# One hybrid attention and Fourier layer on eight cores: how the query and key builds leave PSUM

**Profile.** How to read it: one execution, slowest core, us unless ns; L and a number is a source line. 1 busy time by engine, 2 the same in 40 slices (tenths; PEclk the granted TensorE clock), 3 DMA queues, 4 the chain that set the end, 5 groups by cost and what they waited for, 6 DMA issues and landing times.

```text
span 933.3 us, 17866 instructions; the slowest of 8 cores (924.5 to 933.3 us)
## 1 busy us (share of the span) xinstructions
PE 861.8 (92%) x6367; PEld 434.6 (47%) x6367; DVE 329.8 (35%) x558; ACT 445.3 (48%) x669; POOL 187.0 (20%) x206
## 2 busy tenths in 40 slices
PE   0668879799999999999999999999999999999997
PEld 0333333465565555555444444444444444444443
DVE  0226566974334455546252332111112222121112
ACT  3047656899999999999632111111111111111111
POOL 3044321100000233322352110012321000000322
PEclk9979999999999999999999999999999999999999
DMA  8993833584642182152897989577231654410232
GB/s 176 194 251 86 168 83 55 115 142 112 99 71 92 37 169 92 66 118 91 136 249 139 146 132 159 80 105 166 91 135 46 91 78 58 65 27 1 91 136 90
DMA packets 71956, 103.53 MB, mean 111 GB/s; under 512 B 20272, under 2 KB 49456, under 8 KB 71744
## 3 DMA queue, kind: packets, MB, share of 16 engines
q0 software_dynamic: 37792, 46.47, 34.7%
q1 hardware_dynamic: 34080, 55.93, 20.2%
HBM read 125.58 MB, written 16.78 MB: 153 GB/s over the span
## 4 chain that ended last, share of the span: by engine, by line
PE 79%; DMA 7%; DVE 5%; issue 4%; POOL 2%; ACT 2%; SPq 1%; DVEq 0%; POOLq 0%; ACTq 0%
PE ps L853 16%; PE ps L838 15%; PE ps L833 15%; PE ps L662 11%; PE ps L686 7%; PE ps L553 5%; DMA win<-w_in 4%; PE ps L752 3%; DMA h2T<-p7xw 2%; PE ps L721 1%; PE ps L745 1%; DMA QT<-Rq 1%; PE ps L620 1%; ACT junk L875 1%; POOL Rq L1405 1%
## 5 line engine op out<-in xcount | busy, mean ns | idle before, releaser
L969 ACT ACTIVATE PT<-ps 128x1024 bf16<-128x1024 f32 x230 | 228.1, 1035 | 8.7 <-PE ps L662 4.8
L838 PE MATMUL ps<-h2T,wst 128*128 128x512 bf16 x704 | 166.3, 379 | 0.5 <-DVE act L1319 0.5
L833 PE MATMUL ps<-h2T,wst 128*128 128x512 bf16 x704 | 166.3, 379 | 0.0
L662 PE MATMUL ps<-QT,KT 96*128 96x512 bf16 x512 | 161.7, 379 | 2.3 <-ACT PT L969 1.5
L981 ACT ACTIVATE sg<-ps 128x512 f32<-128x512 f32 x88 | 52.5, 597 | 232.1 <-PE ps L833 232.0
L853 PE MATMUL ps<-wd,act 128*128 128x512 bf16 x704 | 152.3, 379 | 0.0
L1319 DVE TENSOR_TENSOR act<-sg,ps 128x512 bf16<-128x512 f32 x88 | 60.5, 688 | 219.5 <-PE ps L838 219.2
L686 PEld LDWEIGHTS ps<-Vt,PT 128*128 128x128 bf16 x1840 | 84.3, 97 | 61.2 <-issue 15.0
L838 PEld LDWEIGHTS ps<-h2T,wst 128*128 128x128 bf16 x704 | 68.8, 98 | 83.8 <-issue 1.0
L853 PEld LDWEIGHTS ps<-wd,act 128*128 128x128 bf16 x704 | 68.9, 98 | 83.1
L833 PEld LDWEIGHTS ps<-h2T,wst 128*128 128x128 bf16 x704 | 68.8, 98 | 82.9 <-issue 0.4
(11 more groups left out here) (177 smaller groups left out, 769.7 us busy)
## 6 DMA issues: line engine op xcount, KB each, us to landing
wst<-w_gate POOLq DMA_DIRECT2D x10, 1024.0 KB, 12.8
wst<-w_up POOLq DMA_DIRECT2D x10, 1024.0 KB, 17.7
xst<-x SPq DMA_DIRECT2D x16, 512.0 KB, 8.6
wring<-w_ada POOLq DMA_DIRECT2D x4, 2048.0 KB, 20.5
p7x<-x SPq DMA_DIRECT2D x16, 512.0 KB, 4.9
x1s<-p7x SPq DMA_DIRECT2D x16, 512.0 KB, 3.2
p7x<-x1s SPq DMA_DIRECT2D x16, 512.0 KB, 4.1
out<-p7x SPq DMA_DIRECT2D x15, 512.0 KB, 2.9
```

The source lines that it names most:

```text
L662: s = e.matmul(pb(n % 5), lhsT=k_of(h, n % 18), rhs=QTl[tq][0:96, h, :], start=True, stop=True)
L833: m = e.matmul(pb(6), lhsT=wst[k % 2][0][:, kc, fi * 128:(fi + 1) * 128], rhs=h2T[tok // 512][:, kc, :], start=kc == 0, stop=kc == 7)
L838: m = e.matmul(pb(7), lhsT=wst[k % 2][1][:, kc, fi * 128:(fi + 1) * 128], rhs=h2T[tok // 512][:, kc, :], start=kc == 0, stop=kc == 7)
L969: e.activation(out=pt_of(m)[:], in_=psum[:, n0 % 5:n0 % 5 + k, :].rearrange("p a b -> p (a b)"), func=AF.Exp).then_inc(a_exp, 1)
```

**Starting point.**

| what | before |
|---|---|
| median of 3 runs (lowest to highest) | 933.5 us (933.2 to 935.77) |
| the profiled execution's own time | 934.85 us |
| its span, the slowest core (all cores) | 933.3 us (924.5 to 933.3) |
| PE busy over the span | 861.8 us (92%) |
| ACT busy, DVE busy | 445.3 us (48%), 329.8 us (35%) |
| PE busy in 60 to 160 us | 85.4 us of 100 |
| DMA that spreads the key rotary rows (KT<-krs), issue to landing | min 3.0, median 5.6, max 7.8 us |
| DMA that spreads the query rotary rows (QT<-Rq), issue to landing | min 2.0, median 4.7, max 8.0 us |

**Computes.**

```python
h_lat = modulate(rms_norm(x, g_pre_mix), sh_m, sc_m)          # (2048, 1024)
u_f, q_a, kv_a, kr_raw = split(h_lat @ w_in, [512, 768, 896])  # 512, 256, 128, 32 columns
h_ctx = modulate(rms_norm(ctx, g_pre_mix), csh_m, csc_m)       # (256, 1024)
kv_a_c, kr_c = split(h_ctx @ w_in[:, 768:], [128])
# keys and values, 8 heads of 64 + 64; the rotary key (32) is shared by the heads
kn_l, v_l = mla_keys_values(kv_a, g_kv_a, w_kv_b);  kr_l = axial_rope(kr_raw, row, col)
kn_c, v_c = mla_keys_values(kv_a_c, g_kv_a, w_kv_b)
# queries, 8 heads of 64 + 32
qn_l, qr_l = mla_queries(q_a, g_q_a, w_q_b);        qr_l = axial_rope(qr_l, row, col)
s = (qn_l . k_nope + qr_l . k_rope) * 96 ** -0.5               # per head, 2048 x 2304
attn = softmax(s) @ v
y = concat(fourier_mix(u_f, w_fourier), attn) @ w_out
x = x + gt_m * rms_norm(y, g_post_mix)
x = x + gt_f * rms_norm(swiglu(modulate(rms_norm(x, g_pre_ffn), sh_f, sc_f)), g_post_ffn)
```

**Modification.** Before, ACT and DVE each copied one half (64 rows) of every build to its head's tile. Now one engine copies all 128 rows to the even head's tile (ACT the even builds, DVE the odd ones), and when the four builds of a block are out, SyncE issues one DMA that moves partitions 64 to 127 of the even heads' tiles to partitions 0 to 63 of the odd heads' tiles. The rotary rows of the even heads lie on partitions that this DMA reads, so they are written only when it has landed; SyncE waits for that. The key spread therefore is issued at the event of the block's last key build, no longer at "Nk". krs has two buffers instead of one, in unused partitions of the first query tile; GpSimd waits for the spread before the last one, and VectorE's write of the context rows waits for two spreads instead of three. The last key builds also wait for GpSimd's read of kr1 and kr2, which share their addresses.

```diff
--- before.py
+++ after.py
@@ -266,7 +266,7 @@
     KTc = T("KTc", [128, 8, C], BF16, R0 + 32 * KB)
     kr1 = T("kr1", [128, 512], F32, R0 + 24 * KB)
     kr2 = T("kr2", [128, 512], F32, R0 + 26 * KB)
-    krs = T("krs", [128, 512], BF16, R0 + 28 * KB)
+    krs = [T("krs%d" % i, [128, 512], BF16, R2 + (1 + 2 * i) * KB) for i in range(2)]
     h2T = [T("h2T%d" % i, [128, 8, 512], BF16, (R2 + 16 * KB, R0 + 8 * KB, R0 + 16 * KB, R0 + 24 * KB)[i]) for i in range(4)]
     wsc = T("wsc", [128, 8, 1024], BF16, R0 + 16 * KB)
     wsh = T("wsh", [128, 8, 1024], BF16, R0)
@@ -402,9 +402,8 @@
     def k_of(h, kt):
         return KTl[kt // 4][0:96, h, (kt % 4) * 128:(kt % 4 + 1) * 128] if kt < 16 else KTc[0:96, h, (kt - 16) * 128:(kt - 15) * 128]
 
-    def kdst(g, h):
-
-        return KTc[0:64, h, :] if g == CTX else KTl[LAT[g]][0:64, h, :]
+    def ktile(g):
+        return KTc if g == CTX else KTl[LAT[g]]
 
     def vtile(g, j):
         return 16 + j if g == CTX else 4 * LAT[g] + j
@@ -443,6 +442,7 @@
 
     l_cvec, l_ident, l_small, l_win, l_winu, l_sc, l_sh, l_wq, l_csc, l_wout, l_wf, l_wdn, l_kr, l_rq = [
         sem(n) for n in ("l_cvec", "l_ident", "l_small", "l_win", "l_winu", "l_sc", "l_sh", "l_wq", "l_csc", "l_wout", "l_wf", "l_wdn", "l_kr", "l_rq")]
+    l_qs, l_ks = sem("l_qs"), sem("l_ks")
     l_x = [sem("l_x%d" % i) for i in range(5)]
     l_rope = [sem("l_rope%d" % i) for i in range(2)]
     l_wa = [sem("l_wa%d" % i) for i in range(2)]
@@ -532,11 +532,9 @@
             elif kind == "br":
                 e.wait_ge(v_br, 4 * LAT[g] + 2 * old[2] + old[3] + 1)
             elif kind == "bq":
-                e.wait_ge(a_bq, 4 * LAT[g] + old[2] + 1)
-                e.wait_ge(v_bq, 4 * LAT[g] + old[2] + 1)
+                e.wait_ge(v_bq if old[2] % 2 else a_bq, 2 * LAT[g] + old[2] // 2 + 1)
             elif kind == "bk":
-                e.wait_ge(a_bk, 4 * g + old[2] + 1)
-                e.wait_ge(v_bk, 4 * g + old[2] + 1)
+                e.wait_ge(v_bk if old[2] % 2 else a_bk, 2 * g + old[2] // 2 + 1)
             elif kind == "bv":
                 e.wait_ge(v_bv if old[2] % 2 else a_bv, VEVEN[g] + old[2] // 2 + 1)
 
@@ -640,8 +638,8 @@
             if m == 0:
                 released(last[0])
                 released(last[1])
-                e.wait_ge(a_bk, 16)
-                e.wait_ge(v_bk, 16)
+                e.wait_ge(a_bk, 8)
+                e.wait_ge(v_bk, 8)
                 e.wait_ge(l_kr, 64)
             if m == 1:
                 e.wait_ge(v_qn, 8)
@@ -652,12 +650,12 @@
                 n = n0 + j
                 h, tq = UNITS[n // 18]
                 if n == 12:
-                    e.wait_ge(a_bk, 20)
-                    e.wait_ge(v_bk, 20)
+                    e.wait_ge(a_bk, 10)
+                    e.wait_ge(v_bk, 10)
                     e.wait_ge(l_kr, 80)
                 if n % 144 == 0:
-                    e.wait_ge(a_bq, 4 * (tq + 1))
-                    e.wait_ge(v_bq, 4 * (tq + 1))
+                    e.wait_ge(a_bq, 2 * (tq + 1))
+                    e.wait_ge(v_bq, 2 * (tq + 1))
                     e.wait_ge(l_rq, 64 * (tq + 1))
                 s = e.matmul(pb(n % 5), lhsT=k_of(h, n % 18), rhs=QTl[tq][0:96, h, :], start=True, stop=True)
             s.then_inc(p_s, 1)
@@ -675,8 +673,8 @@
                 e.wait_ge(a_u, 8)
                 e.wait_ge(v_u, 8)
                 e.wait_ge(v_br, 16)
-                e.wait_ge(a_bq, 16)
-                e.wait_ge(v_bq, 16)
+                e.wait_ge(a_bq, 8)
+                e.wait_ge(v_bq, 8)
             if n == 12:
                 e.wait_ge(a_bv, 9)
                 e.wait_ge(v_bv, 9)
@@ -921,14 +919,16 @@
                 g, c = LAT[ev[1]], ev[2]
                 e.wait_ge(p_u, 4 * g + c + 1)
                 e.activation(out=UT[:, c, g * 512:(g + 1) * 512], in_=pb(bank[ev]), func=AF.Copy).then_inc(a_u, 1)
-            elif kind == "bq":
+            elif kind == "bq" and ev[2] % 2 == 0:
                 g, pr = LAT[ev[1]], ev[2]
                 e.wait_ge(p_bq, 4 * g + pr + 1)
-                e.activation(out=QTl[g][0:64, 2 * pr, :], in_=pb(bank[ev], 512, 0, 64), func=AF.Copy).then_inc(a_bq, 1)
-            elif kind == "bk":
+                e.activation(out=QTl[g][:, 2 * pr, :], in_=pb(bank[ev]), func=AF.Copy).then_inc(a_bq, 1)
+            elif kind == "bk" and ev[2] % 2 == 0:
                 g, pr = ev[1:]
                 e.wait_ge(p_bk, 4 * g + pr + 1)
-                e.activation(out=kdst(g, 2 * pr + 1), in_=pb(bank[ev], ntok(g), 64, 128), func=AF.Copy).then_inc(a_bk, 1)
+                if g == 4:
+                    e.wait_ge(g_kr, 4)
+                e.activation(out=ktile(g)[:, 2 * pr, :], in_=pb(bank[ev], ntok(g)), func=AF.Copy).then_inc(a_bk, 1)
             elif kind == "bv" and ev[2] % 2 == 0:
                 g, j = ev[1:]
                 e.wait_ge(p_bv, TILE0[g] + j + 1)
@@ -1058,8 +1058,8 @@
                     e.scalar_tensor_tensor(out=kr1[96:128, :], in0=pb(b, 512, 64, 96), scalar=biasc[64:96, 7, 0:1], in1=ropet[g % 2][64:96, 0, :], op0=ALU.add, op1=ALU.mult)
                     e.scalar_tensor_tensor(out=kr2[96:128, :], in0=pb(b, 512, 96, 128), scalar=biasc[96:128, 7, 0:1], in1=ropet[g % 2][96:128, 1, :], op0=ALU.add, op1=ALU.mult).then_inc(v_kr, 1)
                 else:
-                    e.wait_ge(l_kr, 48)
-                    e.tensor_scalar(out=krs[96:128, 0:C], in0=pb(b, C, 64, 96), scalar1=biasc[64:96, 7, 1:2], scalar2=None, op0=ALU.add).then_inc(v_kr, 1)
+                    e.wait_ge(l_kr, 32)
+                    e.tensor_scalar(out=krs[1][96:128, 0:C], in0=pb(b, C, 64, 96), scalar1=biasc[64:96, 7, 1:2], scalar2=None, op0=ALU.add).then_inc(v_kr, 1)
             elif kind == "Nq":
                 g = LAT[ev[1]]
                 e.wait_ge(a_qrs, g + 1)
@@ -1086,14 +1086,16 @@
                 if n and v == 0:
                     e.wait_ge(g_rq, n)
                 e.tensor_tensor(out=(rq2 if v else rq1)[:], in0=pb(bank[ev]), in1=ropet[g % 2][:, v, :], op=ALU.mult).then_inc(v_br, 1)
-            elif kind == "bq":
+            elif kind == "bq" and ev[2] % 2:
                 g, pr = LAT[ev[1]], ev[2]
                 e.wait_ge(p_bq, 4 * g + pr + 1)
-                e.tensor_copy(out=QTl[g][0:64, 2 * pr + 1, :], in_=pb(bank[ev], 512, 64, 128)).then_inc(v_bq, 1)
-            elif kind == "bk":
+                e.tensor_copy(out=QTl[g][:, 2 * pr, :], in_=pb(bank[ev])).then_inc(v_bq, 1)
+            elif kind == "bk" and ev[2] % 2:
                 g, pr = ev[1:]
                 e.wait_ge(p_bk, 4 * g + pr + 1)
-                e.tensor_copy(out=kdst(g, 2 * pr), in_=pb(bank[ev], ntok(g), 0, 64)).then_inc(v_bk, 1)
+                if g == 4:
+                    e.wait_ge(g_kr, 4)
+                e.tensor_copy(out=ktile(g)[:, 2 * pr, :], in_=pb(bank[ev], ntok(g))).then_inc(v_bk, 1)
             elif kind == "bv" and ev[2] % 2:
                 g, j = ev[1:]
                 e.wait_ge(p_bv, TILE0[g] + j + 1)
@@ -1385,8 +1387,8 @@
             elif kind == "kr" and ev[1] != CTX:
                 g = LAT[ev[1]]
                 e.wait_ge(v_kr, ev[1] + 1)
-                if g:
-                    e.wait_ge(l_kr, 16 * ev[1])
+                if g >= 2:
+                    e.wait_ge(l_kr, 16 * (ev[1] - 1))
                 e.wait_ge(g_xs, nxs)
                 e.wait_ge(g_wpc, 8)
                 if g:
@@ -1394,7 +1396,7 @@
                     if nrq:
                         e.wait_ge(g_rq, nrq)
                     e.wait_ge(g_vones, 1)
-                e.tensor_tensor(out=krs[96:128, :], in0=kr1[96:128, :], in1=kr2[96:128, :], op=ALU.add).then_inc(g_kr, 1)
+                e.tensor_tensor(out=krs[ev[1] % 2][96:128, :], in0=kr1[96:128, :], in1=kr2[96:128, :], op=ALU.add).then_inc(g_kr, 1)
                 e.wait_ge(g_kr, g + 1)
             elif kind == "br" and ev[3] == 1:
                 g, gr = LAT[ev[1]], ev[2]
@@ -1525,18 +1527,26 @@
             kind = ev[0]
             if kind == "t" and 8 <= ev[1] + 5 < 18:
                 load_x(ev[1] + 5)
-            elif kind == "Nk":
+            elif kind == "bk" and ev[2] == 3:
                 g = ev[1]
+                e.wait_ge(a_bk, 2 * g + 2)
+                e.wait_ge(v_bk, 2 * g + 2)
+                e.dma_start(out=ktile(g)[0:64, 1:8:2, :], in_=ktile(g)[64:128, 0:8:2, :]).then_inc(l_ks, 16)
                 if g == CTX:
                     e.wait_ge(v_kr, 4)
                 else:
                     e.wait_ge(g_kr, LAT[g] + 1)
-                dst = KTc if g == CTX else KTl[LAT[g]]
-                e.dma_start(out=dst[64:96, :, :], in_=krs[96:128, 0:ntok(g)].unsqueeze(1).to_broadcast([32, 8, ntok(g)])).then_inc(l_kr, 16)
+                e.wait_ge(l_ks, 16 * (g + 1))
+                e.dma_start(out=ktile(g)[64:96, :, :], in_=krs[g % 2][96:128, 0:ntok(g)].unsqueeze(1).to_broadcast([32, 8, ntok(g)])).then_inc(l_kr, 16)
             elif kind == "bq" and ev[2] == 3:
                 g = LAT[ev[1]]
```

(7 more changed lines are left out.)

**Effect.** Run time went up by 2.2%.

| what | before | after |
|---|---|---|
| median (lowest to highest), 4 runs each | 933.35 us (932.6 to 935.77) | 955.24 us (952.69 to 956.0) |
| ratio to before (95% interval) | 1 | 1.0222 (1.0198 to 1.0246) |
| span of the slowest core (all cores) | 933.3 us (924.5 to 933.3) | 953.3 us (944.6 to 953.3) |
| PE busy, core 0 in both profiles, 6367 matmuls each | 857.9 us | 872.3 us |

The change made the kernel 2.2% slower, about 21 us. The eight profiled cores put the loss into two stretches of equal size. Each number is the median of 8 cores: the front is counted from GpSimd's first krs sum to the first score matmul, attention from there to the start of the last score matmul over latent keys (the few over context keys that follow it take 1.2 us more, before and after alike).

What follows compares the result with a forecast made beforehand. The prediction took the front stage to be bound by PE and by the order of the small steps. It summed 933.5 - 4 + 5 + 4 = 938.5 us and predicted 938 us, between 932 and 944.

Steps and rivals of the forecast that it cites:

- The relief of the copying engines: Front stage: 32 half copies on DVE become 16 full ones, DVE and ACT each lose some 10 us of work; gain 4 us.
- The wait for the context's krs: Front: DVE's context krs write waits for block 1's shift and spread, ending near 131 to 133 us, not 124.7; loss 5 us.
- Attention's start: Query rows behind a shift move prow's clearing 4 to 5 us back; last keys reach scores near 174 to 177; together 4 us.

**Why the prediction was wrong.**

I forecast 938 us, 4.5 us slower; it was 955.24 us against 933.35, 21.9 us slower. The direction was right and both waits were foreseen. The cost of each was mis-sized, the first one most: 5 us forecast, 13 measured.

**Main cause.** The change puts DMAs that wait for each other in front of two instructions that everything else needs: VectorE's write of the context's rotary keys (krs), and the start of attention. (A shift is the new DMA that moves the odd heads' rows to their own tiles; a spread is the DMA that writes the rotary rows beside them, and it now waits for the shift.) With a buffer of its own for the context's rotary keys the kernel took 941.0 us; with the last block's copies and spreads as before 945.9 us; with both 933.2 us, a ratio to before of 0.999 (0.9975 to 1.0005). The shifts together with the relief that they allow cost nothing that can be measured: seven of the nine (five of keys, four of queries) were still made in that last kernel.

**The relief of the copying engines (forecast 4 us).** About right in the front: with everything of the change kept but every build again copied by two engines, the front was 4.5 us longer. Against the kernel before, the relief and the shifts together made the front 2.9 us shorter where both stalls were removed. It did not reach the end: the kernel with two engines copying took 955.5 us, a ratio of 1.0233 against 1.0222, and the one with both stalls removed had an attention stage 1.8 us longer than before, and a time 0.1% lower, which lies inside the interval. Why attention takes it back was not tested. In the kernel where two engines copied, VectorE, arriving later, waited 3.0 to 5.4 us for the query rows of attention's start instead of the 4.4 to 7.6 us with the change, which fits a landing that other loads set.

**The wait for the context's krs (forecast 5 us): the step that failed.** The forecast took the 124.8 us at which VectorE wrote these rows before, let shift and spread land at 131 to 133 us, and gave TensorE 2 us of other work meanwhile. Each of these three was off, and all in the same direction. All times here are medians of the 8 cores, counted on each core from GpSimd's first krs sum, as the cores do not start alike.

- The write came at 63.3 us instead of 53.9, so 9.4 us later; the forecast had 6 to 8.
- Without the wait it would not come at 53.9 us, which was itself the end of a wait of 1.3 us for a spread, but at 51.5 us, as with the context's own buffer. So the wait cost 11.9 us at this point.
- The other work hardly existed: VectorE stood 10.7 to 13.6 us, and TensorE, over the cores, only 0.7 to 1.1 us less.

Removing this wait alone shortened the front from 106.05 to 93.1 us, 13 us; the last 1.1 us of them arise behind the write. The wait is not a matter of a faster VectorE: it was free for the write only 1.4 us earlier than before, and where every build was again copied by two engines it waited as long, 12.1 us against 12.0.

**SyncE's queue.** Nearly half of that wait is one that the forecast did not speak of. On core 0 block 1's last key copy was done at 119.1 us, and its shift was issued only at 124.3 us, because the query spreads before it in the queue were waiting for the query shift, 9.2 us in all; over the cores the key shift was issued 4.1 to 6.9 us behind the last copy. No run removed this delay alone. The Trainium skill ("DMA: Bandwidth & Descriptors", Anatomy of one DMA) says that the DMA engines do not wait on semaphores, any wait happens on the issuing sequencer. The trace agrees: a wait for one transfer delayed the next one's issue by 5 us.

**The clock, left out of the sum.** After each stall TensorE's granted clock fell, to means of 0.61 to 0.66 over 10 us between the levels 1.2 and 2.4 GHz; before, it was 1.00 on the same core from 170 us, 6 us into attention. An estimate from those windows: behind the first stall 7.30 us busy at 0.61 would be 2.8 us less at full clock, and behind the second 6.75 and 8.06 us at 0.66 and 0.62 would be 5.4 us less. Over the whole span this core's matmuls were busy 872.3 us instead of 857.9 us, with the same 6367 instructions. It is the extreme one: of the six cores with all matmuls on record the medians are 867.5 and 858.6 us, 8.9 us apart. The Trainium skill ("TensorE: Matmul & The Clock Gate", Part 1) puts it as "the default state is throttled, and activity releases the throttle". The traces agree: the low stretches come right behind the idle ones.

**Attention's start (forecast 4 us): mis-sized.** Both places were named rightly. The last keys, copied at 170 us on core 0, reached the scores at 183.3 us, 13 us later, inside the 12 to 15 that I had given. But I had them read first at 174 to 177 us; in the kernel before the first score that reads them started 5.4 us behind the first score, at 172.7 us, so my own landing already meant a wait of 1 to 4 us. The clearing of prow moved back by 6 us against the first score, forecast 4 to 5. TensorE's own waits on core 0 were 3.6 us for the last keys and 1.9 us for VectorE's division (0 to 3.6 and 1.4 to 3.5 us over the cores). What was missing is what follows them: the matmuls at the low clock, and ScalarE's exponentials, which set attention's pace and then wait for the scores. In the first 40 us of attention the granted clock was 0.79 instead of 1.00 and ScalarE was idle 9.5 us instead of 1.3 (medians). Attention was 10.5 us longer, and putting the last block back shortened it by 7.4 us. How this divides between keys and queries stays open: put back alone they brought 5 and 7 us of the whole time, with intervals of about 4 us either way. That the query rows are enough shows on a core of the kernel with the context's own buffer: no score waited for keys, TensorE stood 3.4 us behind VectorE's division, and the granted clock of the 10 us from within that stall on was 0.50.

So the sum of the terms by the runs, in place of -4 + 5 + 4, is about -3 + 13 in the front and +10.5 in attention.

**What to carry to other kernels.**

When a change puts a new wait on a DMA in front of an engine, count its cost from the moment at which the instruction would run with no wait at all, and not from the end of the older, shorter wait that stood there. Take the landing time from transfers beside the same loads (here 2.4 to 3.6 us with little other traffic, 8.6 to 10 us beside a 2 MB weight load), and grant other engines work meanwhile only where the trace shows it. A wait in the queue of the engine that issues DMAs delays every later DMA; a spare buffer for the one write that meets it was worth 14 us here, at the price of 1 KB in each partition. A stall of TensorE of several microseconds should be priced with the matmuls behind it at the low clock, and with what the engine that sets the pace loses by them. And a time on one core is compared with the same core, or counted from a mark that every core has.

**What the runs showed of the hardware.**

- A copy from PSUM of 128 rows took as long as one of 64: 0.690 against 0.688 us on VectorE for 512 columns, 0.591 against 0.583 us on ScalarE.
- A DMA from SBUF to SBUF of 256 KB between partitions took 3.6 us from issue to landing at 181 us and 8.6 and 10.0 us beside other loads, on the same core; one of 128 KB took 2.4 us.
- The score matmul of 512 columns took 0.38 us at the full granted clock and up to 0.63 us where it was low; that a stall of under 4 us (3.6 us, and 1.9 us some 9 us later) leaves two windows of 10 us at 0.66 and 0.62 was more than I had expected.
